# Two mixer blocks in one kernel: norms in another order, heads normed one by one, one weight ring for three feeds

### What is the reference?

```python
def _rmsnorm(x, g):
    y = xf * lax.rsqrt(jnp.mean(xf * xf, axis=-1, keepdims=True) + EPS)
    return (y * g).astype(x.dtype)

def _head_norm(y, g):
    mu = jnp.mean(y, axis=-1, keepdims=True)
    yc = y - mu
    var = jnp.mean(yc * yc, axis=-1, keepdims=True)
    out = (yc * lax.rsqrt(var + EPS)).reshape(y.shape[:2] + (-1,))
    return out * g
...
# first block: 4 heads of mLSTM, 4 heads of retention, both directions
u = _rmsnorm(h, norm_g)
proj = jnp.einsum('bnd,dk->bnk', u, w_in)
y_ret = _head_norm(ret, ret_gn_g) * jax.nn.silu(rg)
y_ml = _head_norm(mlstm * sigmoid(mo), mlstm_gn_g)
h = h + concat(y_ret, y_ml) @ w_out
h = h + _expert_choice_ffn(_rmsnorm(h), ...)       # 16 experts
h = _rmsnorm(h, final_norm_g)
# second block: u feeds everything below
u = _rms_norm(h, norm_mix_w)
proj = u @ w_in                                    # z, xbc, dt, dq, dk, dv, mq, gates
y_ssd = groupnorm(ssd(...) * silu(z)) * ssd_norm_w
merged = gates[0] * (y_ssd @ w_ssd_br) + gates[1] * (y_dil @ w_dil_br) + gates[2] * (y_mem @ w_mem_br)
h = h + merged @ w_out
hn = _rms_norm(h, norm_ffn_w)
h = h + _peer(hn, ...)                             # product keys, 16384 experts
```

### What was edited?

- `normalise` and `final_norms`: where no kept copy is wanted, ScalarE instead of VectorE scales the rows; the casts of the first weight chunk go ahead of the casts of the turned rows (in `final_norms` later than before); the low part of the first chunk is taken by VectorE (`first_low`), and the second chunk is split one tick later; gain rows and others are loaded on semaphores of their own, some of them later.
- mLSTM and retention: `head_norm` over all heads becomes `head_moments` and `head_scaled` for one head, called while later heads are in work; only the last head is left for the end. In retention the multiplication by `gn` goes to `rg` ahead of the heads, and the rotation waits for its two tables alone.
- The three feeds of the second block share one ring. A feed that `primes` the next loads and splits the next one's first two chunks in its last ticks. The row of gains of the SSD norm is loaded inside the feed. Side rows have three slots for two.

```diff
...
+                def scale_here(n):
+                    i, rows, _ = tiles[n]
+                    if n >= 2:
+                        act.wait_ge(turn_done, n - 1)
+                    act.activation(row(n), x[:rows, i, :], ACT.Copy, scale=rstd[:rows, n:n + 1]
+                                   ).then_inc(scale_done, 1)
+
...
-                if feed is not None:
+                if feed is not None and not prime:
                     feed.act(act, 0, n_tiles + 1)
                 act.wait_ge(inverted, 1)
                 act.activation(rstd[:, :], inv[:, :], ACT.Sqrt).then_inc(rooted, 1)
+                if kept is None:
+                    act.wait_ge(rooted, 1)
+                    scale_here(0)
+                    scale_here(1)
+                if prime:
+                    feed.act(act)
                 for n in range(n_tiles if split else 0):
                     if kept is None:
                         act.wait_ge(gain_done, n + 1)
                     else:
                         act.wait_ge(turn_done, n + 1)
                     act.copy(part(xT[0], n), to_split(n)).then_inc(high_done, 1)
-                    if prime and n == 0:
-                        feed.act(act)
-                    elif feed is not None:
+                    if kept is None and n + 2 < n_tiles:
+                        scale_here(n + 2)
+                    if feed is not None and not prime:
                         feed.act(act, n + 1, n_tiles + 1)
...
-                scale(0)
+                if kept is not None:
+                    scale(0)
                 for n in range(n_tiles):
-                    if n + 1 < n_tiles:
+                    if kept is not None and n + 1 < n_tiles:
                         scale(n + 1)
+                    if prime and n == 0:
+                        feed.first_low(dve)
...
+                for dst, src in late_loads:
+                    sp.dma_start(dst, src).then_inc(late_in, 16)
...
+        self.name, self.side_shape, self.ahead = name, side, None
+        self.offset, self.primed = offset, primed
+        if primed:
+            self.loaded = {0, 1}
+        if ring is None:
+            ring = (st.sb(name + "_raw", [P, 2, k_max, wide]), st.sb(name + "_high", [P, 2, k_max, wide], F32R),
+                    st.sb(name + "_low", [P, 2, k_max, wide], F32R))
+        self.raw, self.high, self.low = ring
+        self.side_in = [st.sem(f"{name}_side_in{r}") for r in range(SIDES)] if self.sides else []
         self.raw_in = [st.sem(f"{name}_raw_in{r}") for r in range(2)]
         self.high_done, self.low_done, self.product_done = (
             st.sem(f"{name}_{s}") for s in ("high_done", "low_done", "product_done"))
         self.taken = {"act": st.sem(name + "_taken_by_act"), "dve": st.sem(name + "_taken_by_dve")}
         self.stored = [st.sem(f"{name}_stored{r}") for r in range(4)] if self.stores else []
+        if not primed:
+            self.attach(st)
...
+    def primes(self, ahead):
+
+        assert ahead.primed and ahead.offset == (self.offset + self.n_chunks) % 2
+        self.ahead = ahead
+
+    def loads(self):
+
+        return self.n_chunks + (2 if self.ahead is not None else 0)
+
+    def chunk(self, c):
+
+        return (self, c) if c < self.n_chunks else (self.ahead, c - self.n_chunks)
...
     def split_tick(self, c):
         if c < 2:
-            return 0
-        return self.when[self.first[c - 1]] + (1 if self.first[c] - self.first[c - 1] >= 4 else 0)
+            return c if self.dve_first else 0
+        if c > self.n_chunks:
+            return self.when[-1] + 1
+        return self.when[self.first[c - 1]] + (1 if self.last[c - 1] - self.first[c - 1] >= 3 else 0)
...
-            for c in range(self.n_chunks):
+            for c in range(2 if self.primed else 0, self.loads()):
                 if t == self.split_tick(c):
-                    act.wait_ge(self.raw_in[c % 2], 16 * (c // 2 + 1))
+                    owner, at = self.chunk(c)
+                    act.wait_ge(owner.raw_in[at % 2], 16 * (at // 2 + 1))
                     if c >= 2:
                         act.wait_ge(self.product_done, self.last[c - 2] + 1)
-                    act.copy(self.slot_of(self.high, c), self.slot_of(self.raw, c)).then_inc(self.high_done, 1)
...
+    def first_low(self, dve):
+
+        if self.dve_first:
+            dve.wait_ge(self.high_done, 1)
+            dve.tensor_tensor(self.slot_of(self.low, 0), self.slot_of(self.raw, 0),
+                              self.slot_of(self.high, 0).bitcast(F32), ALU.subtract).then_inc(self.low_done, 1)
...
+            for c in range(2 if self.primed else 0, self.loads()):
+                if t == self.split_tick(c) and not (c == 0 and self.dve_first):
+                    owner, at = self.chunk(c)
+                    pool.wait_ge(owner.high_done, at + 1)
+                    pool.tensor_tensor(owner.slot_of(owner.low, at), owner.slot_of(owner.raw, at),
+                                       owner.slot_of(owner.high, at).bitcast(F32), ALU.subtract
+                                       ).then_inc(owner.low_done, 1)
...
-def head_norm(dve, order, act_sem, dve_sem, y, tiles, stats, moments, inv):
-
...
+def head_moments(dve, order, var_ready, y, tiles, h, stats, moments, inv):
+
+
+
+    n_t = len(tiles)
+    cs, part = slice(h * n_t, (h + 1) * n_t), slice(h * P, (h + 1) * P)
+    for n, (i, rows, _) in enumerate(tiles):
+        order.issue(dve.bn_stats(stats[:rows, h * n_t + n, :], y[:rows, i, part]))
     order.settle()
-    for c, i, rows, part in parts:
-        order.issue(dve.bn_aggr(moments[:rows, c, :], stats[:rows, c, :]))
+    for n, (i, rows, _) in enumerate(tiles):
+        order.issue(dve.bn_aggr(moments[:rows, h * n_t + n, :], stats[:rows, h * n_t + n, :]))
     order.settle()
-    order(dve.tensor_scalar(inv[:, :], moments[:, :, 1], EPS, None, ALU.add))
-    dve.reciprocal(inv[:, :], inv[:, :]).then_inc(dve_sem, 1)
-    dve.wait_ge(act_sem, 1)
-    for c, i, rows, part in parts:
+    order(dve.tensor_scalar(inv[:, cs], moments[:, cs, 1], EPS, None, ALU.add))
+    dve.reciprocal(inv[:, cs], inv[:, cs]).then_inc(var_ready, 1)
+
+
+def head_scaled(dve, order, root_ready, y, tiles, h, moments, inv, factor):
+
+
+
+    n_t, part = len(tiles), slice(h * P, (h + 1) * P)
+    dve.wait_ge(root_ready, h + 1)
+    for n, (i, rows, _) in enumerate(tiles):
+        c = h * n_t + n
         order.issue(dve.tensor_scalar(y[:rows, i, part], y[:rows, i, part], moments[:rows, c, 0:1],
                                       inv[:rows, c:c + 1], ALU.subtract, ALU.mult))
+    order.settle()
+    for whole, rows in ((slice(0, NT), P), (slice(NT, NT + 1), META)):
+        order.issue(dve.tensor_tensor(y[:rows, whole, part], y[:rows, whole, part], factor(whole, rows, part),
+                                      ALU.mult))
     order.settle()
 
...
-                for dst, src in ((cos[:, :], io["c_cos"]), (sin[:, :], io["c_sin"]), (ahead[:, :], io["c_ahead"]),
-                                 (behind[:, :], io["c_behind"]), (diag[:, :], io["c_diag"]),
+                sp.dma_start(cos[:, :], io["c_cos"]).then_inc(trig_in, 16)
+                sp.dma_start(sin[:, :], io["c_sin"]).then_inc(trig_in, 16)
+                for dst, src in ((ahead[:, :], io["c_ahead"]), (behind[:, :], io["c_behind"]), (diag[:, :], io["c_diag"]),
...
                     act.activation(arg[:, :], arg[:, :], ACT.Exp).then_inc(exp_done, 1)
+                    if h >= 2:
+                        root(h - 2)
                     feed.act(act, 2 + h, rounds)
+                    if h == 3:
+                        root(2)
...
+                    if h == 2:
+                        feed.wait_for(dve, rg_last)
+                        for whole, rows in ((slice(0, NT), P), (slice(NT, NT + 1), META)):
+                            order.issue(dve.tensor_tensor(
+                                rg[:rows, whole, :], rg[:rows, whole, :],
+                                gn[:rows, :].unsqueeze(1).broadcast_to([rows, whole.stop - whole.start, MIX]),
+                                ALU.mult))
+                        order.settle()
+                        head_done(0)
+                    if h == 3:
+                        head_done(1)
+                        head_out(0)
...
-                dve.wait_ge(mix_out, 2 * HEADS)
+                head_done(2)
+                head_out(1)
+                head_out(2)
                 feed.dve(dve, 2 + HEADS, rounds)
-                head_norm(dve, order, root_ready, var_ready, y, ALL_TILES, stats, moments, inv)
-                feed.wait_for(dve, rg_last)
-                whole = [(slice(0, NT), P), (slice(NT, NT + 1), META)]
-                for tiles, rows in whole:
-                    order.issue(dve.tensor_tensor(
-                        y[:rows, tiles, :], y[:rows, tiles, :],
-                        gn[:rows, :].unsqueeze(1).broadcast_to([rows, tiles.stop - tiles.start, MIX]), ALU.mult))
```

(123 more changed lines are left out.)

206 lines of the change are left out of this document (95 added, 111 removed).

### What does the profiler show before the change?

One profiled execution on the slowest core, in us unless ns is written; L12 is line 12 of the kernel. 1 busy time (PEld: TensorE's weight loads), 2 busy tenths in 40 slices (PEclk: granted clock), 3 DMA queues, 4 the chain that ended last, 5 costly groups with the idle time before them and its releaser, 6 DMA issues. The chain is left out here.

```text
span 4440.5 us, 57913 instructions
## 1 busy us (share of the span) xinstructions
PE 4036.9 (91%) x21768; PEld 3185.6 (72%) x21768; DVE 3026.5 (68%) x3687; ACT 2273.3 (51%) x2904; POOL 1200.6 (27%) x558
## 2 busy tenths in 40 slices
PE   6896769999999999999699789788889999999999
PEld 6785646666666666666479777667788999988787
DVE  5254468888888888888546362343499877688885
ACT  3332146767677667677335245322336989433332
POOL 2121120001100001100122222223343545676662
PEclk8898879999999999999799899789899999999999
DMA  2222168999999999999433322322336899999995
GB/s 88 67 68 74 55 260 338 369 374 372 367 373 362 363 375 374 367 375 360 145 97 95 140 85 69 102 86 76 119 131 214 296 349 351 362 355 371 361 367 199
DMA packets 294835, 1082.17 MB, mean 244 GB/s; under 512 B 23186, under 2 KB 163730, under 8 KB 246520
## 3 DMA queue, kind: packets, MB, share of 16 engines
q1 hardware_dynamic: 254088, 936.49, 56.3%
q0 software_dynamic: 40560, 143.16, 8.8%
HBM read 1001.57 MB, written 77.97 MB: 243 GB/s over the span
## 5 line engine op out<-in xcount | busy, mean ns | idle before, releaser
L1606 ACT CAST moe_expert_high<-moe_expert_raw 128x2048 fp32r<-128x2048 f32 x570 | 973.3, 1759 | 368.9 <-DMA moe_expert_raw<-in_w_up_blocks 121.4
L1382 DVE TENSOR_TENSOR moe_expert_low<-moe_expert_raw,moe_expert_high 128x2048 fp32r<-128x2048 f32 x380 | 816.9, 2197 | 166.1 <-ACT moe_expert_high L1606 166.0
L2931 ACT CAST peer_high<-peerbuf_table_raw 128x1024 fp32r<-128x1024 f32 x256 | 256.0, 1050 | 426.5 <-PE peer_ps L2913 262.7
L1382 DVE TENSOR_TENSOR ffn_expert_low<-moe_expert_raw,moe_expert_high 128x2048 fp32r<-128x2048 f32 (+1 forms) x192 | 362.7, 1930 | 57.7 <-ACT moe_expert_high L1606 57.5
L1500 POOL DMA_INDIRECT scratch_h<-ffn_result,ffn_y_rows x16 | 60.8, 3799 | 1239.5 <-DVE ffn_result L1645 1239.5
L303 PE MATMUL peer_ps<-peerbuf_hnT_high,peer_high 128*128 128x384 f32 x1024 | 353.9, 346 | 20.7 <-POOL peer_low L2735 10.9
L304 PE MATMUL peer_ps<-peerbuf_hnT_high,peer_low 128*128 128x384 f32 x1024 | 344.5, 336 | 0.0
L305 PE MATMUL peer_ps<-peerbuf_hnT_low,peer_high 128*128 128x384 f32 x1024 | 344.5, 336 | 0.0
L2735 DVE TENSOR_TENSOR peer_low<-peerbuf_table_raw,peer_high 128x1024 fp32r<-128x1024 f32 x185 | 259.3, 1429 | 83.9 <-ACT peer_high L2931 83.7
L303 PE MATMUL ffn_up_p<-moe_expert_high,ffn_x_high 128*66 128x512 f32 (+1 forms) x768 | 288.2, 375 | 6.4 <-DVE ffn_expert_low L1382 4.5
L304 PE MATMUL ffn_gate_p<-moe_expert_high,ffn_x_low 128*66 128x512 f32 (+1 forms) x768 | 291.4, 379 | 0.0
(11 more groups left out here) (548 smaller groups left out, 10187.7 us busy)
## 6 DMA issues: line engine op xcount, KB each, us to landing
moe_expert_raw<-in_w_gate_blocks SPq DMA_DIRECT2D x80, 2048.0 KB, 9.7
moe_expert_raw<-in_w_up_blocks SPq DMA_DIRECT2D x80, 2048.0 KB, 9.2
moe_expert_raw<-in_w_down_blocks SPq DMA_DIRECT2D x80, 2048.0 KB, 9.8
peerbuf_table_raw<-in_peer_down_t SPq DMA_DIRECT2D x64, 1024.0 KB, 7.7
peerbuf_table_raw<-in_peer_up_t SPq DMA_DIRECT2D x64, 1024.0 KB, 8.3
scratch_a<-peer_gelu SPq DMA_DIRECT2D x64, 384.0 KB, 9.3
scratch_g<-peer_spread SPq DMA_DIRECT2D x24, 1024.0 KB, 13.9
peer_spread<-scratch_g SPq DMA_DIRECT2D x16, 1536.0 KB, 12.6
```

Of the source, the lines that this page charges most:

```text
L1382: return engine.tensor_tensor(self.half_of(self.low, q, h), self.half_of(self.raw, q, h), self.half_of(self.high, q, h).bitcast(F32), ALU. ...
L1606: act.copy(half_of(high, q, h), half_of(raw, q, h)).then_inc(high_done, 1)
L2931: act.copy(high[:, q % 2, cols], raw[:, q % PR_RAW, cols]).then_inc(high_done, 1)
```

### How long did it take before?

| what | us |
|---|---|
| time, median of 3 runs (lowest, highest) | 4439.33 (4438.41, 4445.05) |
| the profiled execution | 4442.34, its span 4440.5 |
| TensorE busy in the span | 4036.9 (91%), mean granted clock 0.951 |
| VectorE, ScalarE, GpSimd busy | 3026.5, 2273.3, 1200.6 |
| TensorE busy in 0 to 40 | 7.22, granted clock 0.82 |
| in 300 to 400 (end of mLSTM, start of retention) | 69.62, granted clock 0.78 |
| in 400 to 500 (retention) | 76.28, granted clock 0.89 |
| in 2160 to 2300 (two norms, start of the second block) | 117.02, granted clock 0.88 |
| in 2450 to 2600 (end of the first feed, start of the second) | 114.57, granted clock 0.86 |
| VectorE's norm after mLSTM, from the first multiplication by `mo` at 325.48 to the end of `gn` | 17.3 |
| VectorE's norm after retention, from the first statistics at 478.75 to the end of `rg` | 19.3 |
| the expert stage, 1950 to 2100 | TensorE busy 149.23, DMA engines busy 95% |

### What happened to the run time?

Run time went down by 1.5%.

The changed kernel took 4375.66 us (median of 4 runs, 4368.09 to 4383.09) against 4442.19 us of the kernel before, measured on the same chip (median of 4 runs, 4438.41 to 4445.82). The ratio is 0.9853, with a 95% interval of 0.9834 to 0.9872: 66.5 us, or 1.5%, faster. The profiled executions lie 74.2 us apart (4368.09 against 4442.34).

What follows compares the result with a forecast made beforehand. The prediction took TensorE, busy for 91% of the span, to bound the kernel. Its terms came to 64 us off and 12 back, a net 52 off the kernel before, giving 4387 us, between 4360 and 4418.

Steps and rivals of the forecast that it cites:

- What bounds it: Whole kernel: TensorE bounds it, busy for 91% of the span; its idle time between the changed stages can be won.
- the expert stage shifts as a whole: Expert stage: bound by DMA, so it only moves in time; no gain of its own was claimed.
- The norm behind mLSTM: Turn after mLSTM: TensorE idles 9.0 us while VectorE norms all heads for 17.3; one head in four left, 7 off.
- that behind retention: After retention: 17.4 us of TensorE idleness against a norm of 19.3, less a quarter, 12 us off.
- The rotation: Retention's rotation: it no longer waits for five tables, 3 us off.
- The first norm: Start of kernel: of 32.9 us waiting 19.3 stay; scaling on ScalarE and one chunk split instead of two, 8 off.
- the final norms: The two final norms: 38.1 us, mostly their own chain, 4 us off.
- the step that missed: Second block: waits of 15.0 (gate feed), 9.9 (SSD gains), 6.9 us (merge feed) nearly vanish: 14, 7 and 5 off.
- The last norm and the third side slot: The last norm and a third slot for side rows: 4 us off for both together.
- The 12 us back for table loads and the like: Head roots on ScalarE between exponentials cost table loads, and moved splitting delays other casts: 12 us lost.
- The strongest way to the other side: Per-head norms and roots delay exponentials and weighting in every head, eating the gain and 15 us more: 4455 us; slower 0.03.
- the sum of 52: Whole kernel: terms of 64 us off together, less 12 us back, giving the forecast of 4387 us.

Runs made afterwards that it cites:

- the norms' part alone: Kernel before with only the order within the norms, first chunk's low part on VectorE, second chunk split later, loads on own semaphores: 4426.53 us, ratio 0.9964.

### Why was the prediction right in the sum and wrong in its terms?

The main cause of the measured 66.5 us is the part on the heads of the first block: TensorE no longer stands idle while VectorE norms four heads behind mLSTM and behind retention, the rotation starts on its own two tables, and more products of the feed run in the gate stage ahead of mLSTM. Put alone into the kernel before, this part took 35.7 us off (ratio 0.9917, 0.9894 to 0.994). The norm head by head, without the new ticks and the rotation's own wait, took 21.6 us off (0.9951, 0.9931 to 0.9971): a third of the whole, and the largest single piece that was run. The parts nearly add up: 35.7 for the heads, 15.2 for the order within the norms, 13.4 lost when the third slot for gate rows is taken away, and 0.4 lost when each feed has its own ring, together 64.7. The smaller of these are uncertain: by the ratios the slot is worth about 10 and the ring about 3.6, with an interval of some 8 us each way on every kernel. The load of the SSD gains inside the feed was not run by itself; in the trace its wait fell from 9.9 to 6.2 us.

Below, a gain of a stage is read from landmarks in the two traces: the start of the first or last matmul on a tile, before and after.

The prediction was 4387 us, between 4360 and 4418. The time is 4375.7, inside the range; that it is so close is in part luck, as the sum below shows.

- What bounds it. That TensorE's idle time between stages was there to be won held: its busy time moved by 5.7 us in a span shorter by 74.2. That the expert stage shifts as a whole held within 2.0 us; that DMA bounds it is not what its row says, as TensorE is busy for 149.23 of 150 us there beside 95% of the DMA engines.
- The norm behind mLSTM was to give 7 us, that behind retention 12. The landmarks show 9.9 and 13.7. With the heads' norms alone put in, by themselves, they were 6.7 and 13.8. The mechanism was right and the sizes near, as VectorE's work at the end falls to one head: behind mLSTM it runs from 316.19 to 323.52, which is 7.3 us instead of 17.3.
- The rotation was to give 3 us and gave 7.7. VectorE waited for the slowest of seven loads there, 11.39 us, and now waits 4.64 us for its two tables, 6.8 us less: this term was mis-sized. With the heads' norms put in and the wait for all seven kept, this stretch stayed at 46.9 us (47.4 before).
- The first norm was to give 8 us and gave 4.7 up to the first projection (44.9 to 40.2), of which 4.0 reach mLSTM. The slow scaling went, but each tile is now a chain of 3.47 us through two engines. In the final norms 4 was forecast, 7.7 came. The routing norm between them, which the same edit changes, had no term; it gained 2.6, and 1.2 with the norms' part alone.
- "In the second block the gate feed's first chunk (15.0 us), the load of the SSD gains (9.9) and the merge feed's first chunk (6.9) nearly vanish: 14, 7 and 5 off" is the step that missed. Of these 26 us the stretch from the last SSD product to the norm of the memory shows 3.7. With a ring for each feed put back, the waits of 16.0 and 6.8 us return and the median rises by only 0.4 us. Three things stood in the way. First, the second chunk of the next feed goes into the slot that the last chunk of this feed holds, so its split starts behind the last product: ScalarE casts it at 2462.03, GpSimd takes its low part from 2464.01 to 2468.51, and with the barrier TensorE stands for 9.0 us. Second, as TensorE begins sooner, it is sooner through both chunks, and the third one's load stands behind 4.6 MB of attention inputs: 18.3 us to land, TensorE idle for 5.5 us instead of 2.1. With that load put first the chunk lands after 6.0 us and the idle time is back at 2.1. Third, the 9.9 us ahead of the SSD norm were not the load alone: for 5.00 us of them VectorE was still finishing the SSD stage, which it does in the changed kernel too (2417.89 to 2422.89, TensorE idle for 6.2).
- The last norm and the third side slot were to give 4 together and gave 15.5. The last norm gave about 4.2. The slot gave 11.3 by the traces with three slots and with two: before, VectorE waited 18.4 us in the last branch for gate rows that could be loaded only when a slot of two was free. This wait went on through VectorE to the low part of the merged rows, for which TensorE stood idle for 10.8 us ahead of the output projection; with three slots it is 3.3. The prediction named neither wait, and its term of 4 for both gains had no row behind it.
- The 12 us back for table loads and the like hardly showed. Around mLSTM and retention (160 to 510) ScalarE loads tables 18 times instead of 12, at 1283 ns each, so 7.7 us more (in the first norm of the changed kernel the load begins at 17.09 and the root behind it at 18.38, with nothing in between). The mLSTM heads do not show that: with the heads' norms put in and the ticks left alone, TensorE stands idle for 14.9 us in them and 15.5 before. The retention heads lost 1.8 (1.9 in that kernel). The strongest way to the other side, that the heads' norms hold up the weighting, did not come about. The Trainium skill, page "ScalarE: Activation LUTs", section "What ACT_TABLE_LOAD costs", states about 1283 ns for the load and about 1380 ns more for a drain. The first figure is that of the rows; of the second these rows show nothing, and the measurement decides.

So the sum of 52 held against 66.5 because errors cancelled. In the traces the stretches that had a term gained 62.2 us for a forecast of 64: the slot with the last norm (15.5 for 4), the rotation (7.7 for 3) and the final norms (7.7 for 4) made up for 22 us that the shared ring and the gains' load did not bring. All other stretches gained 12.0 us where 12 back was forecast, together the 74.2 of the two traces. This is luck in the sizes.

Not all of what the landmarks show is the change. Within memory attention the changed kernel gains 4.4 us from the first to the last scores, but so does the kernel with the heads' part alone (4.5), which changes no line of that stage, and the changed kernel with two slots gains 0.1. The granted clock goes with it: 1.00 in this stretch in the changed kernel and in that with the heads' part alone, 0.90 before and with two slots. The expert stage, which no kernel changes, came out from 2.0 us shorter to 4.8 longer than before in the seven other traces. So a single stretch is good to a few us only, and part of the 74.2 us between the two profiled executions is variation; the medians differ by 66.5.

The slow scaling of the first norm stood beside GpSimd. In the trace before, the 4.98 us scaling began at 31.01, during the second of two subtractions of GpSimd, which ended at 35.44, and the same scaling took 0.75 us when it began at 24.77, ahead of them. The kernel before (start, us, engine, line, operation):

```profile
24.77 0.75 DVE L206 TENSOR_SCALAR norm_scaled<-top_h,norm_rstd 128x1024 f32<-128x1024 f32 x1
...
25.48 9.96 POOL L596 TENSOR_TENSOR mix_proj_mix_low<-mix_proj_mix_raw,mix_proj_mix_high 128x2048 fp32r<-128x2048 f32 x2 [25.02 <-ACT mix_proj_mix_high L584]
```

The Trainium skill, page "SBUF — State Buffer", section "Who interferes with whom", says that VectorE and GpSimd share a pair of ports under an exclusive lock, and that with VectorE in a mode that uses both of its pairs, which `tensor_scalar` can enter, the one that comes later is blocked for the other's whole instruction. The trace before agrees: the 4.98 us scaling ended at 35.99, 0.55 us behind the subtraction. The changed kernel has GpSimd idle throughout the first norm (its first split begins at 42.02), and no such instruction is left there.

### What carries over to other kernels?

A norm over all heads behind a loop over heads belongs into the loop where another engine is the bound one: only the last head's share stays exposed, and here six more table loads cost little, as the mLSTM heads lost nothing and the retention heads 1.8 us. A weight ring shared across stages hides the first chunk, but price the second and third too: the slot's last reader and the queue of loads ahead of them decide what is left, and a load that is needed soonest goes ahead of bulky ones. When an engine off the bound path waits for DMA time after time, follow its waits to the next stage's start before pricing them: VectorE's 18.4 us of waiting for gate rows ended as 10.8 us of idle TensorE, and a third slot was worth 11.3 us in the trace.

### What was not expected of the hardware?

- A 1 MB load issued right behind 4.6 MB and 0.8 MB on the same queue took 18.3 us to land; issued ahead of them it took 6.0 us, while the 4.6 MB load was put back by only 2.2 us (13.5 to 15.7).
- The granted clock of TensorE in the stretch from the turn after mLSTM to the turn after retention rose from 0.84 (343 to 506 before) to 0.93 (324 to 467 after), with idle waits of 10.1 and 17.4 us in it shortened to 3.3 and 4.7. The same matmuls are busy for 118.46 us before and 114.78 after, 3.7 us less. The kernel with the norms' part alone, which leaves this stretch as it was, had 0.84 too. The gain in busy time is not secure: the changed kernel with two side slots, the same code in this stretch, had 0.90 and 118.87 us.
- The same instructions ran at either of the clock's two levels from one execution to another: the 24 transpositions ahead of dilated attention took 421 ns each in the changed kernel, at a granted clock of 0.50 (1.2 GHz), and 272 ns in the kernel before, at 1.00 (2.4 GHz). This is not the change: the kernel with the heads' part alone, which changes nothing in that stage, also has a median of 421 ns.
